# A streaming encoder layer with 32 experts: down weights of one expert in freed places, a first refill by quarters, and filler matmuls around the routing

**Profiler page.** One profiled execution on the slowest core, in us unless ns is written; L12 is line 12 of the kernel. 1 busy time (PEld: TensorE's weight loads), 2 busy tenths in 40 slices (PEclk: granted clock), 3 DMA queues, 4 the chain that ended last, 5 costly groups with the idle time before them and its releaser, 6 DMA issues.

```text
span 506.8 us, 6958 instructions
## 1 busy us (share of the span) xinstructions
PE 456.3 (90%) x2699; PEld 254.2 (50%) x2699; DVE 194.2 (38%) x603; ACT 101.9 (20%) x248; POOL 18.0 (4%) x49
## 2 busy tenths in 40 slices
PE   5999999999999999999688999999996999779881
PEld 4556544555666756555474637554532535234220
DVE  1300001244553644636774235243450524314145
ACT  4021402253322313222200101001010102001023
POOL 6000021000000001000000000000000000000000
PEclk9799999999999989999769899699998999979987
DMA  8998652300008614004549999999999999999933
GB/s 297 347 387 234 214 205 75 133 1 0 0 1 311 249 43 126 25 1 167 207 145 378 400 373 422 415 360 420 412 422 412 420 416 416 422 411 416 408 154 124
DMA packets 38889, 131.36 MB, mean 259 GB/s; under 512 B 10482, under 2 KB 10534, under 8 KB 31176
## 3 DMA queue, kind: packets, MB, share of 16 engines
q1 hardware_dynamic: 37712, 127.66, 65.4%
q0 software_dynamic: 608, 1.62, 0.8%
q10 hardware_dynamic: 536, 1.62, 0.8%
HBM read 127.69 MB, written 3.19 MB: 258 GB/s over the span
## 4 chain that ended last, share of the span: by engine, by line
PE 75%; DMA 15%; DVE 4%; ACT 2%; issue 2%; SPq 1%; ACTq 0%; DVEq 0%
PE bank L1544 71%; DMA gu_ring<-in_w_expert_gate_up 14%; PE bank L1574 1%; PE bank L1664 1%; PE bank L1770 1%; SPq L533 1%; DMA X<-in_x 1%; ACT gu_ring L807 0%; DVE BT L1306 0%; DVE r_kT L1329 0%; DVE r_xT L1054 0%; PE bank L1740 0%; DVE BT L1303 0%; PE bank L1608 0%; ACT V L935 0%
## 5 line engine op out<-in xcount | busy, mean ns | idle before, releaser
L1544 PE MATMUL bank<-gu_ring,r_xT 128*32 128x512 f32 (+1 forms) x560 | 82.7, 629 | 11.7 <-DMA gu_ring<-in_w_expert_gate_up 11.7
L1544 PE MATMUL bank<-r_xT,gu_ring 128*128 128x384 f32 x192 | 66.2, 504 | 2.4 <-DVE r_xT L1054 2.4
L1544 PEld LDWEIGHTS bank<-gu_ring,r_xT 128*32 128x32 f32 (+1 forms) x560 | 26.2, 122 | 65.1 <-issue 64.4
L1544 PE MATMUL bank<-BT,r_qz 128*128 128x128 f32 x384 | 48.3, 289 | 4.5 <-DVE BT L1306 4.5
L1544 PEld LDWEIGHTS bank<-BT,r_qz 128*128 128x128 f32 x384 | 46.8, 204 | 9.9 <-issue 7.5
L1544 PEld LDWEIGHTS bank<-r_xT,gu_ring 128*128 128x128 f32 x192 | 37.5, 197 | 28.4 <-DMA gu_ring<-in_w_in 2.6
L1544 PE MATMUL bank<-r_xs 128*128 128x512 f32 x96 | 49.1, 643 | 0.0
L1544 PE MATMUL bank<-r_xT,dn_ring 128*128 128x384 f32 x128 | 42.6, 486 | 0.0
L1404 DVE TENSOR_TENSOR X<-X,bank 128x512 f32<-128x512 f32 x42 | 28.9, 688 | 21.8 <-PE bank L1544 21.4
L1544 PE MATMUL bank<-dn_ring,V 128*32 128x512 f32 x256 | 30.9, 619 | 5.8 <-ACT V L935 4.6
L1544 PEld LDWEIGHTS bank<-r_xT,dn_ring 128*128 128x128 f32 x128 | 24.0, 190 | 15.0
(11 more groups left out here) (315 smaller groups left out, 475.9 us busy)
## 6 DMA issues: line engine op xcount, KB each, us to landing
gu_ring<-in_w_expert_gate_up SPq DMA_DIRECT2D x60, 1024.0 KB, 15.8
dn_ring<-in_w_expert_down SPq DMA_DIRECT2D x28, 1024.0 KB, 17.2
gu_ring<-in_w_in SPq DMA_DIRECT2D x4, 2048.0 KB, 12.0
dn_ring<-in_w_in SPq DMA_DIRECT2D x2, 2048.0 KB, 19.2
gu_ring<-in_w_out SPq DMA_DIRECT2D x2, 2048.0 KB, 9.5
gu_ring<-in_w_expert_gate_up SPq DMA_DIRECT2D x8, 512.0 KB, 17.4
dn_ring<-in_w_expert_down SPq DMA_DIRECT2D x8, 512.0 KB, 15.9
r_xs<-in_cache_k SPq DMA_DIRECT2D x8, 256.0 KB, 6.4
```

The costliest lines, as they stand in the source:

```text
L1544: return te.matmul(out, lhsT, rhs, start=start, stop=stop, **kw)
```

**Timings so far.**

| | before |
|---|---|
| time, median of 3 runs | 508.91 us (504.84 to 508.98) |
| profiled execution: time | 508.93 us |
| profiled execution: span | 506.8 us |
| mean granted TensorE clock | 0.943 |
| TensorE matmuls busy | 456.3 us (90%) |
| VectorE busy | 194.2 us (38%) |
| ScalarE busy | 101.9 us (20%) |
| DMA | 131.36 MB, mean 259 GB/s |

**Task.**

```python
def trunk_layer(...):
    xn = rmsnorm(x, norm_mix_g)
    q, k, v, lf, bg, cg, h = project(xn, w_in, b_forget)     # (1024, 3080) weights
    o_a = attend(q, k, v, lf)                                # 8 heads of 64
    o_b, new_conv = short_conv(bg, cg * h, conv_state, conv_w)
    merged = concatenate([rmsnorm(o_a, norm_attn_g), rmsnorm(o_b, norm_conv_g)])
    x = x + merged @ w_out
    x = x + hier_moe(rmsnorm(x, norm_ffn_g), ...)
...
def hier_moe(xn, w_rg, b_rg, w_re, b_re, w_gu, w_dn):
    # top-1 of 4 groups, then top-2 of its 8 experts for each token
    ...
    for gi in range(N_GROUPS):
        gate, up = split(einsum('nd,edf->nef', t, w_gu[gi]), 2)   # w_gu: 32 experts x 1024 x 512
        hmid = silu(gate) * up * comb
        out = out + einsum('nef,efd->nd', hmid, w_dn[gi])         # w_dn: 32 experts x 256 x 1024
```

**Change tried.** It does six things. Four of the 512-column parts of the first expert's down weights of quad 1 (1 MB together) are loaded into places of `r_xT`, `r_sc` and `r_kT` that attention has left, as soon as the third tile's router product is done, and `down(1)` reads them there. The refill of the first half of the gate/up weights for quad 1 is issued in two quarters, the first after two of eight steps of quad 0's product. The third tile's rows are multiplied with the gain on VectorE ahead of the norm and scaled by ScalarE afterwards. The first weights (q) are loaded in two halves with a semaphore each. Six matmuls whose result nobody reads (128x128 by 128x512) are put on TensorE: one before the third tile's router product, three before the last rank product, two after the counts. Three semaphores are merged with others.

```diff
+        extra_dn = [r_xT[:, 2 * D:2 * D + 512], r_xT[:, 2 * D + 512:3 * D], r_sc[:, :],
+                    r_kT[:, :, :].rearrange("p c t -> p (c t)")[:, 4 * F:4 * F + 512]]
...
+            for half in range(2):
+                ks = slice(half * HALF_K, (half + 1) * HALF_K)
+                sp.dma_start(chunk["q"][:, ks, :], w_in[:, ks, cols["q"]:cols["q"] + 512]).then_inc((ld_q_half, ld_chunk["q"])[half], 16)
...
+            sp.wait_ge(g_full, g_of["lg", TT - 1] + 1)
+            for i in range(2 * FT):
+                sp.dma_start(extra_dn[i], w_dn[WIDE][:, i // 2, (i % 2) * 512:(i % 2 + 1) * 512]).then_inc(ld_dn_extra, 16)
             load_spare()
             for n in range(1, QUADS):
-                sp.wait_ge(gu_mid, n)
-                for h in range(WIDE):
-                    load_up(n, h, 0)
+                if n == 1:
+                    sp.wait_ge(gu_quarter, 1)
+                    for h in range(WIDE):
+                        load_up_quarter(n, h, 0, ld_gu[0][h])
+                    sp.wait_ge(gu_mid, 1)
+                    for h in range(WIDE):
+                        load_up_quarter(n, h, 1, ld_gu[0][h])
+                else:
+                    sp.wait_ge(gu_mid, n)
+                    for h in range(WIDE):
+                        load_up(n, h, 0)
                 sp.wait_ge(gu_full, n)
...
-                    for h in range(WIDE):
+                    for h in range(1 if n == 1 else 0, WIDE):
                         load_down(n, h)
...
+            act.wait_ge(rs2_done, TT)
+            s.activation(xn2[:, TT - 1, :].rearrange("p (k q) -> p k q", k=KT), xg_last.rearrange("p (q k) -> p k q", k=KT),
+                         ACT.Copy, scale=rs2[:, TT - 1:TT]).then_inc(xn2_done, 1)
...
+            dve.wait_ge(*g_place[g_of["oA", TT - 1, 1]])
+            v.tensor_tensor(xg_last, X[:, TT - 1, :], gbc, ALU.mult)
             rstd2_last()
-            gained_rows(TT - 1)
             job_evac(("lg", TT - 1))
...
+            def filler(times):
+
+                for i in range(times):
+                    mm(bO[0][:, :], ident[:, :], xn2[:, 0, 0:512])
+
...
             job(("x2", TT - 1))
+            pe.wait_ge(o_evac, UNITS)
+            pe.wait_ge(xn2_done, 1)
+            filler(1)
             job(("lg", TT - 1))
 
             pe.wait_ge(t_evac, t_jobs)
             for t in range(TT):
+                if t == TT - 1:
+                    filler(3)
                 pe.wait_ge(oh_done, t + 1)
...
             ins.then_inc(cnt_full, 1)
+            filler(2)
...
+                        if n == 0 and k == 1:
+                            ins.then_inc(gu_quarter, 1)
...
+                            if n == 1 and h == 0:
+                                w = extra_dn[2 * j + half]
```

More of the change, by code:

```diff
@@ L115, in build @@
         last_row = r_xT[0:2 + 2 * NB, 2 * D + 512:3 * D]
+        xg_last = r_xT[:, 0:D]
         xgT = [r_xT[:, D * i:D * (i + 1)].rearrange("p (k s) -> p k s", k=KT) for i in range(2)]
@@ L288, in build @@
         ld_wo = [sem("ld_woA"), sem("ld_woB")]
+        ld_q_half = sem("ld_q_half")
         ld_small = sem("ld_small")
@@ L314, in build @@
         g_evac_dve = sem("g_evac_dve")
-        qz_zero = sem("qz_zero")
         f_full = sem("f_full")
@@ L373, in build @@
         gu_mid = sem("gu_mid")
+        gu_quarter = sem("gu_quarter")
+        ld_dn_extra = sem("ld_dn_extra")
         gu_full = sem("gu_full")
@@ L398, in build @@
         ov_w = sem("ov_w")
-        ov_base_set = sem("ov_base_set")
         ov_pick = sem("ov_pick")
@@ L498, in _ @@
                 sp.dma_start(X[:, t, :], a["x"][t * P:(t + 1) * P, :]).then_inc(ld_x[t], 16)
+            for half in range(2):
+                ks = slice(half * HALF_K, (half + 1) * HALF_K)
+                sp.dma_start(chunk["q"][:, ks, :], w_in[:, ks, cols["q"]:cols["q"] + 512]).then_inc((ld_q_half, ld_chunk["q"])[half], 16)
             for c in "qkvChB":
-                sp.dma_start(chunk[c], w_in[:, :, cols[c]:cols[c] + 512]).then_inc(ld_chunk[c], 16)
-                if c == "q":
+                if c != "q":
+                    sp.dma_start(chunk[c], w_in[:, :, cols[c]:cols[c] + 512]).then_inc(ld_chunk[c], 16)
+                else:
                     sp.dma_start(wf[:, :, 0:H], w_in[:, :, cols["f"]:cols["f"] + H]).then_inc(ld_f, 16)
@@ L662, in _ @@
             g.memset(nc_p[:, :], 0.0).then_inc(consts, 1)
-            g.memset(r_qz[:, :], 0.0).then_inc(qz_zero, 1)
-            pool.wait_ge(qz_zero, 1)
+            g.memset(r_qz[:, :], 0.0).then_inc(qz_ones, 1)
+            pool.wait_ge(qz_ones, 1)
             one_at = qz.rearrange("p (c s) t -> p c s t", s=2)
             g.memset(one_at[HD:HD + 1, :, 0, :], 1.0).then_inc(qz_ones, 1)
-            pool.wait_ge(qz_ones, 1)
+            pool.wait_ge(qz_ones, 2)
             g.memset(one_at[0:1, :, 1, :], 1.0).then_inc(qz_ones, 1)
-            pool.wait_ge(qz_ones, 2)
+            pool.wait_ge(qz_ones, 3)
             g.memset(pnorm[0][:, :], 0.0).then_inc(consts, 1)
@@ L752, in g_copy @@
                     if n == 0:
-                        act.wait_ge(qz_ones, 2)
+                        act.wait_ge(qz_ones, 3)
                     for half in range(2):
@@ L1487, in _ @@
                 with dve.Fori(0, n_ov) as i:
-                    v.tensor_copy(base_now[:, :], ov_base[:, 1:OVROWS][:, bass.ds(i, 1)]).then_inc(ov_base_set, 1)
-                    dve.wait_ge(ov_base_set, i + 1)
+                    v.tensor_copy(base_now[:, :], ov_base[:, 1:OVROWS][:, bass.ds(i, 1)]).then_inc(ov_c, 1)
+                    dve.wait_ge(ov_c, i * 5 + 1)
                     for c in range(2):
@@ L1494, in _ @@
                     ins.then_inc(ov_c, 1)
-                    dve.wait_ge(ov_c, i * 4 + 1)
+                    dve.wait_ge(ov_c, i * 5 + 2)
                     v.tensor_tensor(pick[0][:, :, 0:SLOTS], ranked[:, 0, :, :], ranked[:, 1, :, :], ALU.add).then_inc(ov_pick, 1)
@@ L1502, in _ @@
                     v.tensor_scalar_add(gl[:, 0:F], gl[:, 0:F], 1.0).then_inc(ov_c, 1)
-                    dve.wait_ge(ov_c, i * 4 + 2)
+                    dve.wait_ge(ov_c, i * 5 + 3)
                     v.reciprocal(gl[:, 0:F], gl[:, 0:F]).then_inc(ov_c, 1)
-                    dve.wait_ge(ov_c, i * 4 + 3)
+                    dve.wait_ge(ov_c, i * 5 + 4)
                     v.tensor_tensor(gl[:, 0:F], gl[:, 0:F], bank[:, 0:F], ALU.mult).then_inc(ov_c, 1)
-                    dve.wait_ge(ov_c, i * 4 + 4)
+                    dve.wait_ge(ov_c, i * 5 + 5)
                     v.tensor_tensor(gl[:, F:2 * F], gl[:, 0:F], bank[:, F:2 * F], ALU.mult).then_inc(ov_glu, 1)
@@ L1558, in project @@
                 if n == 0:
-                    pe.wait_ge(ld_chunk[kind], 16)
+                    pe.wait_ge(ld_q_half if j == 0 else ld_chunk[kind], 16)
                 w = chunk[kind]
                 for i, k in enumerate(FIRST_K):
+                    if j == 0 and i == HALF_K:
+                        pe.wait_ge(ld_chunk[kind], 16)
                     if j == 0:
@@ L1830, in gate_up @@
                     for h in range(WIDE if n < QUADS - 1 or half == 0 else 0):
-                        pe.wait_ge(ld_gu[half][h], n * 16 + 16)
+                        pe.wait_ge(ld_gu[half][h], n * 16 + (32 if n >= 1 and half == 0 else 16))
                     if n == QUADS - 1 and half == 1:
@@ L1869, in down @@
                 for h in range(WIDE):
-                    pe.wait_ge(ld_dn[h], n * 16 + 16)
+                    if n == 1 and h == 0:
+                        pe.wait_ge(ld_dn_extra, 2 * FT * 16)
+                    else:
+                        pe.wait_ge(ld_dn[h], n * 16 + (0 if n >= 1 and h == 0 else 16))
                 for half, evac, done in ((0, y_evac_a, y_half), (1, y_evac_d, y_full)):
@@ L1877, in down @@
                             rows = slice(h * SLOTS, (h + 1) * SLOTS)
-                            ins = mm(bO[half][rows, :], hT[:, j, rows],
-                                     dn_ring[:, h, j * D + half * 512:j * D + half * 512 + 512], j == 0, j == FT - 1)
+                            w = dn_ring[:, h, j * D + half * 512:j * D + half * 512 + 512]
+                            if n == 1 and h == 0:
+                                w = extra_dn[2 * j + half]
+                            ins = mm(bO[half][rows, :], hT[:, j, rows], w, j == 0, j == FT - 1)
                     ins.then_inc(done, 1)
@@ L1973, in last_step @@
                 for h in range(WIDE):
-                    pe.wait_ge(ld_dn[h], n * 16 + 16)
+                    pe.wait_ge(ld_dn[h], n * 16 + (0 if h == 0 else 16))
                 pe.wait_ge(y_evac_a, n)
```

**Predicted.** From 268.9 to 485 us the DMA refill stream and TensorE were taken as nearly balanced. 1 + 1.5 + 0.5 + 0.5 + 1 plus further earlier refills, about 5 to 5.5 us off 508.9, gave 503.6 us (498.5 to 507.5).

**Outcome.** Run time went down by 1.4%.

| | before | changed |
|---|---|---|
| time, median | 508.75 us (504.07 to 509.59, 6 runs) | 505.3 us (499.03 to 509.32, 6 runs) |
| ratio, 95% interval | | 0.9859 (0.981 to 0.9908) |
| profiled execution: span | 506.8 us | 504.7 us |
| mean granted clock in it | 0.943 | 0.949 |

The ratio leaves out executions over 1.5% above the fastest of the same kernel, and with a kernel whose time spreads over 10 us that is half of them, so that it flatters the change. The mean of all twelve executions of the changed kernel (six here, six in a later experiment) is 503.2 us, against 507.3 us for the 46 of the kernel before that ran beside the experiments, and that makes 0.8%.

The account below looks back on a forecast made before the run.

Parts of the forecast that it names:

- The scaling moved to ScalarE: Between norm and routing: 2.15 us leave VectorE, a multiplication of about 1.1 us, half under a wait, is added: about 1 us gained.
- The fillers: Gather of quad 0: clock held, 7.26 to about 5.2 us; 1.5 to 2 us gained, less some 0.5 us if fillers end late.
- The first weights in halves: Kernel start: projections start at 13.26 us and VectorE's eight outputs pace them anyway; 0 to 1 us gained.
- The 1 MB: Expert refills: worth 2.5 us at 418 GB/s, mostly idle DMA while TensorE frees buffers up to 333 us; counted 1 us.
- The quarters: First gate/up refill for quad 1: quarters only queue behind the 3 MB spare load; 0.5 us gained.
- its way to the other side: Before routing: half-clock fillers, 1.8 us each, delay it 2 to 3 us; low clock in first quads takes the rest: about 509.5 us.

Follow-up runs that it names:

- the moves alone: The kernel before with only the 1 MB in freed places and the quarters of the first refill: 507.08 us, ratio 0.9997.

**Why the prediction was right, and which terms were off.**

**The time.** The kernel went from 508.75 to 505.3 us at the median, ratio 0.9859 (0.981 to 0.9908), and by 0.8% on the means of all executions; 503.6 us (498.5 to 507.5) was predicted. It was right in time and in its main mechanism. That the terms add up to near the measured time is partly chance: 2.5 us were counted for the scaling and the fillers and 3.8 us measured, 1.1 us of them were given back, and none of the 2 us counted for first weights, quarters and 1 MB is shown at a low clock.

**The main cause.** The gain comes from TensorE's earlier arrival at the experts. The stretch from the third tile's last transposes to quad 0's product fell from 20.20 to 16.41 us, the same within 0.01 us in all three profiles of kernels with the fillers and with the scaling on ScalarE. With the fillers taken out of the changed kernel the time was 508.23 us, ratio 1.0012 to the kernel before; with only the 1 MB put back, which leaves the stretch at 16.40 us, the mean was 504.0 us, still 3.4 us below the kernel before. It takes fillers and the shorter VectorE chain together: the kernel before with the fillers alone has 18.51 us, the changed kernel without fillers 19.63 us, so that 1.7 and 0.6 us alone become 3.8 us together. Of the 3.8 us, 1.5 us is the scaling (VectorE reached the router's logits 4.28 us after its last addition to x instead of 5.79), 0.6 us the rank products and one-hots (4.93 to 4.29 us from the third tile's ranks to the gather), and 1.65 us the gather and its copy (7.18 to 5.53 us). Without fillers the scaling's 1.5 us are gained as well, but the gather comes at a clock of 0.52 in 250 to 260 us and takes 0.95 us longer than before, 8.13 us to the product.

**The scaling moved to ScalarE.** It was counted as 1 us and measured 1.5 us. No run has it alone, but in all four profiles of kernels with it the rank products begin 6.59 us after the last transposes, and in the four without it 8.01 to 8.09 us.

**The fillers.** 1.5 to 2 us were counted for the gather, which should run at full clock behind them, less 0.5 us for fillers in the way. The gather's 1.65 us were right (7.26 to 5.59 us busy). The 0.5 us did not exist: the three fillers ended at 251.48 us, the one-hot was ready at 251.28 us by the timeline, and the rank products begin 6.59 us after the last transposes with and without fillers. The 0.6 us of faster rank products were not counted. The clock was 0.50 in 250 to 260 us while TensorE was busy 4.84 of 10 us, and 1.00 with the holes filled. The Trainium skill, in "TensorE: Matmul & The Clock Gate", section "What's actually happening", says that "the default state is throttled, and activity releases the throttle", at 1.2 and 2.4 GHz; this stretch agrees. It does not tell why, in the changed kernel, the clock was 0.67 in 310 to 320 us with TensorE busy in all 10 us.

**The first weights in halves.** 0 to 1 us were counted, because VectorE's eight outputs pace the first projections anyway. That reason was wrong in part: TensorE had waited for the weights, and with the halves alone in the kernel before it idled 1.53 us instead of 2.44 us before the first projection. The 0.9 us lie within what was counted. That kernel's time was 504.96 us, ratio 0.9942 (0.9918 to 0.9966), 2.3 us less on the mean, but the halves are not shown to be the cause. In its profile the lead had shrunk to 0.3 us before 187 us, since the clock was 0.76 in 174 to 188 us instead of 0.88 with TensorE busy throughout; quad 0's product began at 265.27 us, where it had begun at 265.15, and the gain came later, at a higher clock. And the changed kernel without its fillers holds the halves too and took 508.23 us. What the halves are worth stays open.

**The 1 MB.** The prediction called most of its 2.5 us idle DMA time and counted 1 us. Put into the kernel before together with the quarters it measured nothing: 507.08 us, ratio 0.9997 (0.9975 to 1.0018), with the DMA share down to 0.90, 0.91 and 0.85 in the windows in which TensorE freed the places late. In the changed kernel it depends on the clock. With the 1 MB put back, an execution at a clock of 0.974 had a DMA share of 1.01 to 1.03 from 260 us on, so there the stream set the end. At mean clocks of 0.963 and above the changed kernel took 497.9 us and that variant 502.0 us (means of four executions each); at 0.953 and below 507.3 and 505.6 us (five each). Over all executions the means are 503.2 and 504.0 us, which the spread does not tell apart. That the 1 MB pays only at a high clock rests on these times and on the DMA shares at the low clock; no profile shows the changed kernel at a high one.

**The quarters.** Counted as 0.5 us; they were run only together with the 1 MB, and both gave nothing in the kernel before. The merged semaphores were not tested by themselves.

**What was given back.** Quad 0 stood 4.0 us earlier in the profile, but the clock was 0.66 in 270 to 280 us, the gather of quad 1 took 8.36 us instead of 7.25, and from 283 us on only 2.9 us were left. The prediction had a low clock in the first quads only in its way to the other side, not in its sum; the other half of that way, fillers of 1.8 us each at half clock ahead of the ranks, did not happen: three took 2.82 us. And the clock spreads the time more than the change moves it: from the start of quad 0's product to the issue of quad 4's first refill the changed kernel took 355.36 - 261.15 = 94.2 us, the kernel before 358.25 - 265.15 = 93.1 us, and the changed kernel with the 1 MB back 344.29 - 255.82 = 88.5 us at a higher clock. Why an execution keeps the clock or not stays open.

**What to carry to other kernels.**

Filler matmuls paid here because they closed the hole before TensorE's next dense work and ended just as it was ready; they needed the VectorE chain of the same hole shortened to do so, and neither part alone gave half of the whole. A like hole of 2.4 us stands before the gather of quad 1, which took 8.36 us in the changed kernel and 5.62 us in a profile at full clock; fillers there were not tried. Bytes taken out of a nearly full DMA queue were worth nothing while TensorE freed the buffers late: look for windows with a DMA share under 1 before counting them. Where a kernel's time spreads with the granted clock, compare stretches between two events in the profiles before judging by totals: at full clock they agreed within 0.01 us, while the same stretch at half clock took 20.20, 20.36 and 20.60 us in three kernels that do the same work there. And a gain at the start of a kernel has to be followed to the end: the 1.9 us that the halves had at 37 us were 0.3 us at 187 us.

**What the runs showed of the hardware.**

One core alone, with the same kernel and the same inputs, spread from 495.59 to 509.32 us over twelve executions, at mean granted clocks between 0.975 and 0.949. Three profiles of kernels with the same first stage had a clock of 0.91, 0.83 and 1.00 in the first 20 us. A clock of 0.74 over 310 to 330 us, with TensorE busy in all 20 us, stands in five of the eight profiles, the other three have 0.83, 0.91 and 0.98. All four profiles of kernels with the 1 MB moved are among the five, and one of the four others; whether the moved 1 MB has a part in it was not tested. In 174 to 188 us, with TensorE busy in all 14 us, the clock was 0.88 in the kernel before, 0.76 with the halves alone and 1.00 with the moves alone. A full refill stream (share 1.01 to 1.03) moved 414 to 420 GB/s in windows of 20 us. The Trainium skill gives 425 GB/s for 16 MB, issued from GpSimd, in "DMA: Bandwidth & Descriptors", section "Bandwidth"; the windows here, issued from SyncE, come within 3% of that.
